# A hybrid decoder block on 8 cores: all sixteen later modulation chunks worked in the attention steps, every third step, and none in the state-space rounds

## What was changed

The steps at which chunks are worked become 3, 6, ..., 21 (chunks 0 to 6) and 38, 41, ..., 62 (chunks 7 to 15). All of the chunks' loads, products, additions and stores are taken out of the state-space part. The load of the second half's V weights into `wbig` moves from step 23 to step 21, and the second half begins with chunk 7 instead of 6. The arithmetic is the same.

```diff
-        MOD_STEP = {s: n for n, s in enumerate([*range(3, 24, 4), *range(39, 56, 4), 63])}
+        MOD_STEP = {s: n for n, s in enumerate([*range(3, 22, 3), *range(38, 63, 3)])}
...
                 if s in MOD_STEP:
                     mod_store(sp, MOD_STEP[s])
-                    mod_bias(sp, MOD_STEP[s] + 2)
+                    if MOD_STEP[s] < 14:
+                        mod_bias(sp, MOD_STEP[s] + 2)
...
                 if s == 33:
                     pool.wait_ge(a_proj, turn_no["v", 1, 15] + 1)
-                    mod_load(pool, 6)
-                if s == 23:
-                    pool.wait_ge(g_mm, 6)
+                    mod_load(pool, 7)
+                if s == 21:
+                    pool.wait_ge(g_mm, 7)
                     pool.dma_start(out=wv[:], in_=wiv[:, :, 3584:4096]).then_inc(a_wv, 16)
-                elif s in MOD_STEP and s < 63:
+                elif s in MOD_STEP and s < 62:
                     mod_load(pool, MOD_STEP[s] + 1)
...
-        MOD_ROUND = {1: 13, 2: 14, 4: 15}
...   # SyncE, state-space
-            mod_store(sp, 12)
-            mod_bias(sp, 14)
...
-                if ct in MOD_ROUND:
-                    mod_store(sp, MOD_ROUND[ct])
-                    if ct == 1:
-                        mod_bias(sp, 15)
...   # GpSimd, state-space
-            mod_load(pool, 12)
             pool.dma_start(out=Bst[:].rearrange("p (h g) c -> p h (g c)", h=16), in_=sbl.rearrange("h p x -> p h x")[:, :, 128:192]).then_inc(m_bst, 16)
...
-            mod_load(pool, 13)
...
-                if ct in (1, 2):
-                    mod_load(pool, 13 + ct)
...   # VectorE, state-space
-            mod_row(dve, 12, 0)
...
-                if ct in MOD_ROUND:
-                    mod_row(dve, MOD_ROUND[ct], 0)
...   # TensorE, state-space
-                    if tc == 0 and ct == 2:
-                        pe.wait_ge(g_ev, 13)
-                    if tc == 0 and ct - 3 in MOD_ROUND:
-                        pe.wait_ge(g_ev, MOD_ROUND[ct - 3] + 1)
...
-            mod(12, 1)
...
-                if ct in MOD_ROUND:
-                    mod(MOD_ROUND[ct], ct + 2)
```

More of the change, by code:

```diff
@@ L1370, in y_all @@
                 mm.then_inc(m_y, 1)
-            def mod(n, ct):
-                pe.wait_ge(m_uT, 2 * (4 * ct + 3))
-                mod_products(pe, n, 0)
             u_proj(0, range(4))
```

## The computation

```
mod = (silu(c) @ w_mod + b_mod)                 # (2048) @ (2048 x 12288), one row per sequence
sh1, sc1, gt1, sh2, sc2, gt2 = split(mod, 6)
h = rmsnorm(x, g_mix) * (1 + sc1) + sh1         # needs the first 4096 columns of mod
u, q, k, v = split(h @ w_in)
y_ssm = s5_mixer(u, ...)                        # state-space half, GLU at its end
y_att = dilated_attention(q, k, v, positions)   # 8 heads
x = x + gt1 * (concat(rmsnorm(y_ssm), rmsnorm(y_att)) @ w_out)
h = rmsnorm(x, g_ffn) * (1 + sc2) + sh2
x = x + gt2 * ((silu(h @ w_gate) * (h @ w_up)) @ w_down)
return rmsnorm(x, g_final)
```

## The kernel as it stood

| | before |
|---|---|
| time, median of 3 (lowest to highest) | 2104.53 us (2103.84 to 2106.16) |
| time of the profiled execution | 2102.87 us |
| its span on the slowest core | 2101.3 us |
| spans of the eight cores | 2072.7 to 2101.3 us |
| mean granted TensorE clock of the cores | 0.931 to 0.936 |
| TensorE busy | 1785.2 us (85%) |
| VectorE / ScalarE / GpSimd busy | 865.4 / 586.3 / 358.6 us |

### Profiler output for the unedited kernel

How to read it: one execution, slowest core, us unless ns; L and a number is a source line. 1 busy time by engine, 2 the same in 40 slices (tenths; PEclk the granted TensorE clock), 3 DMA queues, 4 the chain that set the end, 5 groups by cost and what they waited for, 6 DMA issues and landing times.

```text
span 2101.3 us, 28818 instructions; the slowest of 8 cores (2072.7 to 2101.3 us)
## 1 busy us (share of the span) xinstructions
PE 1785.2 (85%) x10148; PEld 864.8 (41%) x10320; DVE 865.4 (41%) x1552; ACT 586.3 (28%) x987; POOL 358.6 (17%) x399
## 2 busy tenths in 40 slices
PE   2437988988899778674699799999999999999997
PEld 0114444554455434341344344444444444444443
DVE  7757557876884415461677210101101011023034
ACT  1126544552356524351334100000000000011013
POOL 1000132321133313130444200000000000100100
PEclk8658989999999989896799899999999999999999
DMA  9995498873577579988964796566655543844636
GB/s 196 189 211 177 87 131 124 133 118 72 110 117 108 73 150 157 184 160 179 216 144 121 120 130 81 80 80 81 81 74 71 70 70 88 171 91 63 93 64 161
DMA packets 266398, 253.79 MB, mean 121 GB/s; under 512 B 78064, under 2 KB 242416, under 8 KB 258320
## 3 DMA queue, kind: packets, MB, share of 16 engines
q0 software_dynamic: 211280, 154.42, 52.9%
q1 hardware_dynamic: 54976, 97.52, 15.9%
HBM read 358.09 MB, written 33.91 MB: 187 GB/s over the span
## 4 chain that ended last, share of the span: by engine, by line
PE 67%; DMA 16%; DVE 6%; issue 4%; SPq 3%; ACT 2%; POOL 1%; POOLq 0%; DVEq 0%; another core or an unknown queue 0%; ACTq 0%
PE ps L1850 29%; PE ps L1854 14%; DMA hT<-w_mod 5%; PE ps L1673 5%; DMA wbig<-w_mod 5%; PE ps L844 4%; PE ps L1312 4%; PE ps L174 2%; DVE yT L698 2%; DMA Bst<-sbl 2%; PE ps L834 1%; DMA vgd<-vgsh 1%; SPq L356 1%; DVE Pt L777 1%; PE ps L883 1%
## 5 line engine op out<-in xcount | busy, mean ns | idle before, releaser
L1850 PE MATMUL ps<-yT,hT 128*128 128x512 bf16 x2759 | 607.5, 380 | 4.6 <-ACTq L141 1.5
L1850 PEld LDWEIGHTS ps<-yT,hT 128*128 128x128 bf16 x2816 | 276.1, 98 | 335.8 <-issue 5.3
L1789 DVE TENSOR_TENSOR actT<-ps,sg 128x512 bf16<-128x512 f32 x88 | 60.8, 691 | 554.3 <-PE ps L1850 554.3
L1854 PE MATMUL ps<-yT,actT 128*128 128x512 bf16 x972 | 216.0, 379 | 1.1
L1768 ACT ACTIVATE sg<-ps 128x512 f32<-128x512 f32 x88 | 52.5, 597 | 547.7 <-PE ps L1850 547.7
L844 PE MATMUL ps<-hT,wkqs 128*128 128x512 bf16 x752 | 175.7, 386 | 3.9 <-DVE mrow L182 2.1
L1854 PEld LDWEIGHTS ps<-yT,actT 128*128 128x128 bf16 x992 | 97.1, 98 | 117.0
L834 PE MATMUL ps<-wbig,hT 128*128 128x512 bf16 x499 | 117.4, 394 | 8.8 <-DMA wbig<-w_in 5.7
L1312 PE MATMUL ps<-hT,wkqs 128*128 128x512 bf16 x496 | 116.2, 394 | 9.8 <-ACT wkqs L1138 6.4
L433 POOL TENSOR_TENSOR spare<-spare,sinT 128x512 f32<-128x512 f32 x48 | 61.1, 1274 | 344.1 <-ACT spare L506 344.1
L918 PE MATMUL ps<-hT 128*128 128x512 bf16 x126 | 44.3, 524 | 88.8 <-DMA hT<-w_mod 88.4
(11 more groups left out here) (316 smaller groups left out, 2315.8 us busy)
## 6 DMA issues: line engine op xcount, KB each, us to landing
wbig<-w_mod POOLq DMA_DIRECT2D x16, 2048.0 KB, 19.8
hT<-w_gate POOLq DMA_DIRECT2D x22, 1024.0 KB, 9.4
hT<-w_up POOLq DMA_DIRECT2D x22, 1024.0 KB, 13.6
hT<-w_mod POOLq DMA_DIRECT2D x8, 2048.0 KB, 38.3
yT<-w_down POOLq DMA_DIRECT2D x31, 512.0 KB, 7.6
wkqs<-w_in POOLq DMA_DIRECT2D x24, 512.0 KB, 12.3
cgd<-yT SPq DMA_DIRECT2D x64, 132.0 KB, 3.3
ctab<-cgd SPq DMA_DIRECT2D x8, 1056.0 KB, 9.6
```

What stands on the lines that cost most here:

```text
L1850: mm = pe.matmul(ps[bank], lhsT=wt[:, kt, f2 * 128:(f2 + 1) * 128], rhs=h2T[:, kt, tsl], start=(kt == 0), stop=(kt == KT - 1))
L1854: return pe.matmul(ps[tt], lhsT=actT[:, 4 * fb + fi, tt * 128:(tt + 1) * 128], rhs=wdslot(11 * dc + fb)[:, fi, :], start=(fb == 0 and fi = ...
```

## Timing with the edit

Run time went up by 1.4%.

The changed kernel takes 2133.27 us (median of four runs: 2131.00, 2131.11, 2135.43 and 2233.99 us) against 2105.35 us for the kernel before: ratio 1.0136, 95% interval 1.0102 to 1.0169, so about 28 us slower. The profiled execution took 2135.43 us, with spans of 2114.2 to 2133.9 us.

What follows compares the result with a forecast made beforehand. Attention was taken as mostly bound by TensorE, with the chunks beside it as a serial loop through one buffer. Attention about +113 us and the state-space part about -40 sum to +73: 2178 us, range 2140 to 2205.

Steps and rivals of the forecast that it cites:

- Three steps hold less work than a turn of the loop lasts: In attention, three steps hold about 19 us of work, so every turn lasts as long as the load does.
- The state-space part gives back about 40 us: The state-space part, rid of four chunks' products, the waits for chunk 13 and Bst, and some traffic, changes by about -40 us.
- a wait for a small table queued behind chunk 12: In the state-space part, the wait for Bst, queued behind chunk 12, goes: up to 8.1 us.
- The last term, perhaps 5 us for lighter traffic: In the state-space part, lighter traffic gives back perhaps 5 us more.
- the wait for the gated unit's input would stay: At the end of the state-space part, the wait for the gated unit's input stays; no size was given.
- A turn lasts 27 to 28 us in the first half and 24.6 in the second, +38 and +75 us: In attention, load plus products set each turn, so the first half grows by 38 us and the second by 75.
- chunk 6 at 460 us and 51 us of steps behind it: In attention's first half, six turns bring chunk 6 to about 460 us; ten steps follow, ending near 514 instead of 475.
- 197 - 125: In attention's second half, eight turns from step 38 take 197 us where steps 38 to 63 took some 125: +75.
- Strongest other side: loads of about 15 us let turns fit the steps, attention +20 us: With fewer table writes sharing the queues, attention grows only 20 us, state-space gives back 40: 2085 us; chance of faster 0.05.

## Afterwards

### Why the direction was right and the size wrong

**Main cause of the outcome.** The time rose by 28 us because attention became bound by the serial loop of load and products through one buffer. On the mean of the cores attention grew by 73.6 us, and TensorE's waits for the chunks' weights by 44.0 of them, from 6.9 to 50.9; the state-space part, freed of four chunks, gave back 39.1. With the loads cut to half in the changed kernel those waits fell to 4.3 us, attention ended 63.5 us earlier, and the kernel took 2069.0 us instead of 2133.3. With the loads cut to half in both kernels, attention is only 13.8 us longer in the changed one, about the products of the four moved chunks (4 x 3.5 us). So load length beyond the three steps' work costs about 60 us (73.6 - 13.8), in waits and in the lower clock that follows them.

**"Three steps hold less work than a turn of the loop lasts": right.** On core 2 TensorE waited for 13 of the 16 chunks, up to 9.2 us. The 19 us that three steps were said to hold were close too: with halved loads, and 4.3 us of waits for them left in all of attention, the loads started 19.2 to 19.5 us apart in the first half and 17.7 to 18.3 us in the second.

**"The state-space part gives back about 40 us": right.** It was 39.1, and 37.9 with the four chunks only left out. Its parts, 14 us of products, 12.4 us of waiting for chunk 13, and a wait for a small table queued behind chunk 12, are in the rows of waits. The last was also tried alone: with only the order of these two loads turned round the small load landed after 7.0 us instead of 31.7, the wait of 8 us was gone, and the kernel took about 12 us less by the timed medians and 5 us less by the mean of the spans. The last term, perhaps 5 us for lighter traffic, was not measured alone. That the wait for the gated unit's input would stay is right as well: 32.1 us before and 35.1 after on the mean of the cores.

**"A turn lasts 27 to 28 us in the first half and 24.6 in the second, +38 and +75 us": the step that failed.** The turns measured about 24.2 us (start to start of the loads) and 21.1 us on the same core, and the two halves grew by 19.9 and 53.7 us on the mean of the cores. The products were sized right (3.6 to 6.3 us, 5.1 forecast), the load was not: 23.3 and 18.8 us were taken, and on that core the median of all loads in attention came out at 15.5 us. Six turns that were 3.3 us too long and eight that were 3.5 us too long make 20 + 28 = 48 us. Two loose sums add some 5 us: chunk 6 at 460 us and 51 us of steps behind it end at 511 us, not 514, so +36; and 197 - 125 is +72, not +75. Without both errors the forecast for core 2 would be 113 - 48 - 5 = 60 us; it grew by 69.2, and the other 9 us are not explained.

By the stages, on the mean of the cores, attention was forecast 39 us too long (113 against 73.6), which is nearly all of the 45 us between 2178 and 2133; the rest is the difference between the mean growth of the cores' spans in one profiled execution (33.3 us) and that of the timed medians (28 us).

How did the rows mislead? The 23.3 us of the first half were the longest of five loads there (280 to 480 us, core 2):

```profile
DMA to landing us min/median/max: 17.8/22.4/23.3
```

And all of the rows came from one core, one of the two slowest. The loads in attention, median of each core from 0 to 7, took 19.6, 16.5, 19.1, 16.4, 19.1, 15.8, 15.9, 19.5 us before: in each pair of neighbours one core is slow and one quick. After, they took 16.5, 17.0, 15.5, 16.4, 16.8, 16.0, 16.0, 16.5 us. So the change made loads shorter only on the cores that were slow before, 0, 2, 4 and 7; on the quick ones, 1, 3, 5 and 6, they stayed within 0.5 us. That speaks against the thought that fewer table writes beside each load made it shorter, which should have helped the quick cores as well. The quick core of a pair, core 3, already showed in the kernel before what a load can take (280 to 729 us):

```profile
DMA to landing us min/median/max: 13.8/16.4/26.7
```

And two loads that core 3 issued at 641.2 and 663.7 us of its own time, still in the kernel before, took 13.8 and 14.4 us. Now a load on core 2 with almost nothing of its own core beside it. Before (645 to 668 us), then two loads after (660 to 699 us):

```profile
DMA to landing us min/median/max: 18.5/18.5/18.5
```

```profile
DMA to landing us min/median/max: 13.8/14.1/14.4
```

What the core's DMA engines did during one of them, in 40 slices, 646 to 665 us before (busy tenths, then GB/s) and 678 to 692 us after (GB/s):

```profile
DMA  0000000889999999999999999999999765320000
GB/s 0 0 0 0 0 0 2 43 127 170 162 155 125 125 129 142 149 155 177 183 155 188 203 205 229 196 203 205 207 200 170 125 112 93 60 45 15 13 6 0
```

```profile
GB/s 0 0 0 0 0 35 53 97 135 181 199 193 178 187 164 202 208 211 246 190 199 196 190 202 214 208 214 205 211 205 211 205 205 214 205 225 155 79 38 18
```

Before, the rate sags to 125 GB/s soon after its start and trails off over the last 4 us, although the core's other queues are still and the DMA engines count as 90% busy or more during the sag; after, it holds near 200 until the last 1.5 us. So other transfers of this core did not hold it down. What did is not shown.

The Trainium skill, "HBM Reference", Specifications (TRN2), says that the two cores of a pair share one memory's bandwidth. The pattern of one slow core in each pair agrees with that, but it is inferred: no run here silenced a neighbour, and every core's times count from its own start, so the traces do not show the loads of two cores one over the other. Why the loads of both cores of a pair come out nearly alike in the changed kernel stays open with it; the spans of a pair still differ there, 2126 to 2134 us on one core and 2114 to 2117 us on the other.

**"Strongest other side: loads of about 15 us let turns fit the steps, attention +20 us": half of it came.** The loads did shorten, to a median of 15.5 us on core 2 and 15.5 to 17.0 us on the eight cores, but the reason given, fewer table writes beside them, is not borne out. And with 3.6 to 6.3 us of products and 0.5 to 1.0 us between, a turn still took 24.2 us in the first half and 21.1 us in the second, above the 19 and 18 us that three steps hold. Only with halved loads, of about 10 us, did turns fit.

### What to carry to other kernels

Work that hangs on a single buffer runs at load + use, whatever the engine beside it could do; before spacing it closer, compare that turn with the work between two of them, and count the lower clock after each stall as a cost of its own. Take the length of a load from all cores, and the median, not the longest: a quick core beside a slow one says that the slow one's figure is not the transfer's own. And where a small load that is needed first stands in a queue behind a big one that is needed later, turn them round; that alone gave 5 us of span and about 12 us of measured time here.

### What the runs showed of the hardware

- In the kernel before, the median load of the same 2048x512 piece took 15.8 to 16.5 us on four cores and 19.1 to 19.6 us on the other four, one of each kind in every pair. It is not a property of a core: 0 and 2 were slow there, and with halved loads in the same kernel they were the quick ones of their pairs (9.1 and 9.1 us against 11.5 and 12.4 us on cores 1 and 3). The changed kernel with halved loads has such pairs too: 8.3 to 8.8 us on one core and 10.0 to 11.0 us on the other.
- Halving a load of about 16 us brought it to 9.5 us in the changed kernel (both the mean of the cores' medians). In the kernel before with halved loads, median loads were 8.5 to 9.1 us on one core and 11.5 to 12.8 us on the other in three of the pairs, and 12.0 us on both cores of the fourth.
- Sixteen products took 3.6 us with no wait in front or one of at most 1.8 us, and 5.3 to 6.3 us behind waits of 3.0 to 9.2 us (core 2, second half of attention, both kernels). The granted clock over that half was 0.87 of full speed instead of 0.96.
- A 256 KB load on GpSimd's queue landed 31.7 us after its issue when it stood right behind a 2 MB load, and after 7.0 us when it was issued ahead of it.
